# Gathered down and up rows alternate one by one through eight slots of the arena, and the second layer's modulation is computed inside the first layer

### Which function is being tuned?

```python
def peer_ffn(h, w_q, sub_keys, down, up):
    ...
        q = (xb @ w_q).reshape(n, PEER_HEADS, 2, PEER_DHALF)
        s = jnp.einsum('thpk,pnk->thpn', q, sub_keys).astype(jnp.float32)
        s_top, i_top = lax.top_k(s, PEER_TOPK)
        ...
        best_s, best_pos = lax.top_k(cand_s.reshape(n, PEER_HEADS, -1), PEER_TOPK)
        idx = jnp.take_along_axis(cand_i.reshape(n, PEER_HEADS, -1), best_pos, axis=-1)
        gate = jax.nn.softmax(best_s, axis=-1)
        u = jnp.take(down, idx, axis=0)
        act = jax.nn.gelu(jnp.einsum('thkd,td->thk', u, xb))
        v = jnp.take(up, idx, axis=0)
        return jnp.einsum('thk,thkd->td', (gate * act).astype(v.dtype), v)

def first_block(...):
    ...
    for l in range(DEPTH):
        m = jax.nn.silu(c) @ mod_w[l] + mod_b[l]
        sh1, sc1, g1, sh2, sc2, g2 = jnp.split(m[:, None, :], N_MOD, axis=-1)
        h = rms_norm(x, norm1_g[l]) * (1.0 + sc1) + sh1
        ...
            y = multiscale_pool(h, pool_w[o], pool_scale[o])
        x = x + g1 * y
        h2 = rms_norm(x, norm2_g[l]) * (1.0 + sc2) + sh2
        x = x + g2 * peer_ffn(h2, peer_w_q[l], peer_sub_keys[l], peer_down[l], peer_up[l])
```

### What does the change do?

The gather order now takes single picks: first the 16 down picks of block 0, then a down pick of block g and an up pick of block g-1 in turn, and at the end the 16 up picks of block 15. Gather number i uses slot i modulo 8, and all eight slots are in the arena; the ring lends nothing. Six up rows of the last block (`LAST_MIXED`) are weighted and summed on VectorE, not on TensorE. Ten of the twelve parts of the second layer's modulation are computed on TensorE after the up blocks 4 to 13 of the first layer, two after the up blocks 4 and 5 of the second layer, and the weights follow in the ring in that order. On ScalarE the `gelu` of a block stands behind the diagonals of the block before it.

```diff
@@ -30,6 +30,7 @@
 CAP = 64
 PICKS = 128
 GSLOTS = 16
+SLOTS = 8
 BLOCKS = 16
 EXPERTS = 16384
 HALVES = (32, 16, 8, 4, 2, 1)
@@ -86,20 +87,42 @@
+    return [c] if c in HIDDEN[l] else []
+
+
+def gather_order():
+
+    order = [("down", 0, k) for k in range(GSLOTS)]
     for g in range(1, BLOCKS):
-        order += [("down", g), ("up", g - 1)]
-    return order + [("up", BLOCKS - 1)]
-
-
-ORDER = gather_blocks()
-
-
-def block_no(l, kind, g):
-
-    return len(ORDER) * l + ORDER.index((kind, g))
+        for k in range(GSLOTS):
+            order += [("down", g, k), ("up", g - 1, k)]
+    return order + [("up", BLOCKS - 1, k) for k in range(GSLOTS)]
+
+
+ORDER = gather_order()
+PLACE = {pick: i for i, pick in enumerate(ORDER)}
+
+
+LAST_MIXED = (8, 10, 11, 13, 14, 15)
+LAST_UP = tuple(k for k in range(GSLOTS) if k not in LAST_MIXED)
+UPS = GSLOTS * (BLOCKS - 1) + len(LAST_UP)
+
+
+def up_picks(g):
+
+    return range(GSLOTS) if g < BLOCKS - 1 else LAST_UP
+
+
+def up_no(l, g, k):
+
+    return UPS * l + GSLOTS * g + up_picks(g).index(k) + 1
 
 
 def operand(tag, n):
@@ -301,21 +326,21 @@
 
             return w.rearrange("(k p) n -> p k n", p=P)[:, :, c0:c0 + n]
 
-        loads, freed, wat = [], [], {}
+        loads, slots, freed, wat = [], [], [], {}
+        turn = list(range(RING))
+
+        def enter(load, used):
+
+            turn.append(turn.pop(0))
+            slots.append(turn[-1])
+            loads.append(load)
+            freed.append(used)
 
         def stream(tag, aps, used):
 
             wat[tag] = len(loads)
-            loads.extend(aps)
-            freed.extend(used(c) for c in range(len(aps)))
-
-        lent = {}
-
-        def lend(l):
-
-            lent[l] = [len(loads) % RING, (len(loads) + 1) % RING]
-            loads.extend([None, None])
-            freed.extend([("up_used", BLOCKS * GSLOTS * (l + 1))] * 2)
+            for c, ap in enumerate(aps):
+                enter(ap, used(c))
 
         stream("mod0", [kn(a["mod_w"][0], 512 * c, 512) for c in range(4)], lambda c: ("modp", mod_part(0, c, 1) + 1))
         INC = [(512, 512), (0, 512), (1024, 512), (1536, 256)]
@@ -324,13 +349,14 @@
                lambda c: ("modp", mod_part(0, 4 + c, 0) + 1))
         stream("out1", [kn(a["attn_out_w"], 512 * c, 512) for c in range(2)], lambda c: ("pout1", 2 * c + 2))
         stream("wq0", [kn(a["peer_w_q"][0], 512 * c, 512) for c in range(4)], lambda c: ("pq", 2 * c + 2))
-        lend(0)
-        stream("mod1", [kn(a["mod_w"][1], 512 * c, 512) for c in range(12)], lambda c: ("modp", mod_part(1, c, 0) + 1))
+        stream("mod1", [kn(a["mod_w"][1], 512 * c, 512) for c in range(10)], lambda c: ("modp", mod_part(1, c, 0) + 1))
         stream("pool", [a["pool_w"].rearrange("g (k p) e -> p (g k) e", p=P)], lambda c: ("py_pool", 4))
         stream("wq1", [kn(a["peer_w_q"][1], 512 * c, 512) for c in range(4)], lambda c: ("pq", 8 + 2 * c + 2))
-        lend(1)
+        stream("mod1_rest", [kn(a["mod_w"][1], 512 * c, 512) for c in range(10, 12)],
+               lambda c: ("modp", mod_part(1, 10 + c, 0) + 1))
         ZC = [(512 * c, min(512, Z_W - 512 * c)) for c in range(10)]
-        stream("in2", [kn(a["w_in_2"], c0, n) for c0, n in ZC], lambda c: ("pin2", 2 * c + 2))
+        stream("in2", [kn(a["w_in_2"], c0, n) for c0, n in ZC[0:2]], lambda c: ("pin2", 2 * c + 2))
+        stream("in2_rest", [kn(a["w_in_2"], c0, n) for c0, n in ZC[2:]], lambda c: ("pin2", 2 * c + 6))
         stream("w1k", [a["cmp_w1_k_2"].rearrange("(k p) n -> p k n", p=P)], lambda c: ("hid", 1))
         stream("w1v", [a["cmp_w1_v_2"].rearrange("(k p) n -> p k n", p=P)], lambda c: ("hid", 2))
         stream("nsa", [a["w_proj_nsa_2"].rearrange("(k p) n -> p k n", p=P)], lambda c: ("branch", 4))
@@ -339,24 +365,28 @@
 
         def mod_load(l, c):
 
-            return wat["mod1"] + c if l else wat["mod0"] + c if c < 4 else wat["mod0_rest"] + c - 4
+            first = ("mod0", 0) if c < 4 else ("mod0_rest", 4)
+            if l:
+                first = ("mod1", 0) if c < 10 else ("mod1_rest", 10)
+            return wat[first[0]] + c - first[1]
 
         def slot(i):
 
             _, k, n = loads[i].shape
-            return ring[:, i % RING, 0:k * n].rearrange("p (k n) -> p k n", k=k)
+            return ring[:, slots[i], 0:k * n].rearrange("p (k n) -> p k n", k=k)
 
         w_landed = [S[f"w_landed{i}"] for i in range(RING)]
 
         def wait_weight(eng, i):
-            eng.wait_ge(w_landed[i % RING], 16 * sum(loads[j] is not None for j in range(i % RING, i + 1, RING)))
-
-        def gslot(l, k):
-
-            if k < 8:
-                return G_arena[:, k]
-            part = ring[:, lent[l][(k - 8) // 4], 1024 * (k % 4):1024 * (k % 4) + 1024]
-            return part
+            eng.wait_ge(w_landed[slots[i]], 16 * sum(loads[j] is not None and slots[j] == slots[i] for j in range(i + 1)))
+
+        def gslot(kind, g, k):
+
+            return G_arena[:, PLACE[kind, g, k] % SLOTS]
+
+        def wait_gathered(eng, l, kind, g, k):
+            i = PLACE[kind, g, k]
+            eng.wait_ge(S[f"gathered{i % SLOTS}"], 16 * ((len(ORDER) * l + i) // SLOTS + 1))
 
         g_landed = [S[f"g_landed{i}"] for i in range(2)]
 
@@ -500,23 +537,31 @@
             load_weights("mod0_rest", 8)
             load_weights("out1", 2)
             load_weights("wq0", 4)
-            load_weights("mod1", 2)
+            sp.wait_ge(S["pq"], 8)
+            load_mod1_bias(0)
+            load_weights("mod1", 6)
+            sp.wait_ge(S["mod"], mod_part(1, 4, 0))
+            load_mod1_bias(1)
+            for c in range(6, 10):
+                load_weight(mod_load(1, c))
             sp.wait_ge(S["idx_ready"], 8)
             load_gain(2)
-            sp.wait_ge(S["x_peer"], NT)
-            load_mod_bias(1)
-            for i in range(wat["mod1"] + 2, wat["mod1"] + 12):
-                load_weight(i)
             load_gain(3)
+            sp.wait_ge(S["mod"], mod_part(1, 8, 0))
+            load_mod1_bias(2)
             load_weights("pool", 1)
+            load_weight(wat["wq1"])
             load_gain(4)
-            load_weights("wq1", 4)
+            for c in range(1, 4):
+                load_weight(wat["wq1"] + c)
+            sp.wait_ge(S["pq"], 16)
+            load_mod1_bias(2)
+            load_weights("mod1_rest", 2)
             load_weights("in2", 2)
             sp.wait_ge(S["idx_ready"], 16)
             load_gain(5)
             load_gain(6)
-            for i in range(wat["in2"] + 2, wat["in2"] + 10):
-                load_weight(i)
+            load_weights("in2_rest", 8)
             load_weights("w1k", 1)
             load_weights("w1v", 1)
             load_weights("nsa", 1)
@@ -548,23 +593,22 @@
         @block.gpsimd
         def _(pool):
             for l in range(2):
-                for b, (kind, g) in enumerate(ORDER):
+                for i, (kind, g, k) in enumerate(ORDER):
                     t, hh = g // 8, g % 8
-                    table = a[kind]
-                    if kind == "down":
+                    if kind == "down" and k == 0:
                         pool.wait_ge(S["idx_ready"], 8 * l + g // 2 + 1)
-                    for k in range(GSLOTS):
-                        if b == 0 and k >= 8 and k % 4 == 0:
-                            pool.wait_ge(S["pq"], 8 * l + 2 * ((k - 8) // 4) + 2)
-                        if b:
-                            before, of = ORDER[b - 1]
-                            pool.wait_ge(S[before + "_used"], GSLOTS * (BLOCKS * l + of) + k + 1)
-                        elif l:
-                            pool.wait_ge(S["up_used"], GSLOTS * BLOCKS * l)
-                        pool.indirect_dma_start(
-                            out=gslot(l, k), out_offset=None, in_=table,
-                            in_offset=bass.IndirectOffsetOnAxis(ap=idx_all[:, t, 16 * hh + k:16 * hh + k + 1], axis=0)).then_inc(
-                            S[f"gathered{k}"], 16)
+                    if i >= SLOTS:
+                        before, of, j = ORDER[i - SLOTS]
+                        if before == "down":
+                            pool.wait_ge(S["down_used"], GSLOTS * (BLOCKS * l + of) + j + 1)
+                        else:
+                            pool.wait_ge(S["up_used"], up_no(l, of, j))
+                    elif l and i == 0:
+                        pool.wait_ge(S["x_peer"], NT * l)
+                    pool.indirect_dma_start(
+                        out=gslot(kind, g, k), out_offset=None, in_=a[kind],
+                        in_offset=bass.IndirectOffsetOnAxis(ap=idx_all[:, t, 16 * hh + k:16 * hh + k + 1], axis=0)).then_inc(
+                        S[f"gathered{i % SLOTS}"], 16)
 
 
         @block.scalar
@@ -704,27 +752,30 @@
                 def diagonals(g):
                     t, hh = g // 8, g % 8
                     act_.wait_ge(S["peer_w"], BLOCKS * l + g + 1)
-                    for k in range(GSLOTS):
```

(178 more changed lines are left out.)

### What does the profiler show before the change?

One profiled execution on the slowest core, in us unless ns is written; L12 is line 12 of the kernel. 1 busy time (PEld: TensorE's weight loads), 2 busy tenths in 40 slices (PEclk: granted clock), 3 DMA queues, 4 the chain that ended last, 5 costly groups with the idle time before them and its releaser, 6 DMA issues.

```text
span 2854.5 us, 21674 instructions
## 1 busy us (share of the span) xinstructions
PE 2229.1 (78%) x7751; PEld 1112.4 (39%) x7751; DVE 1174.4 (41%) x2823; ACT 500.8 (18%) x1080; POOL 1029.5 (36%) x1028
## 2 busy tenths in 40 slices
PE   6998847677668687947678667779876889999997
PEld 2463823233223232913233223334445444344333
DVE  1241556766766402566776665310253330011101
ACT  2131111112111112111112111120133010000011
POOL 0000357777777710467777777700000000000000
PEclk8958978888888898978888888889966889999999
DMA  8414589999999968589999999934410069999996
GB/s 323 164 72 148 189 313 402 409 409 409 405 408 409 408 234 308 188 323 396 408 409 407 405 409 409 409 138 161 157 37 0 0 241 393 394 395 393 393 394 238
DMA packets 292267, 864.07 MB, mean 303 GB/s; under 512 B 19368, under 2 KB 26664, under 8 KB 291904
## 3 DMA queue, kind: packets, MB, share of 16 engines
q0 software_dynamic: 147456, 536.94, 47.8%
q1 hardware_dynamic: 144704, 325.73, 30.7%
HBM read 861.54 MB, written 1.05 MB: 302 GB/s over the span
## 4 chain that ended last, share of the span: by engine, by line
PE 58%; DMA 19%; DVE 8%; POOL 6%; ACT 4%; issue 3%; SPq 2%; DVEq 0%; ACTq 0%
PE bank L1705 28%; PE bank L1505 17%; DMA arena<-in_w_up 11%; DMA ring<-in_down,arena 7%; PE bank L1951 5%; POOL ring L564 4%; SPq L537 2%; DVE ring L1075 2%; PE bank L1559 2%; DMA ring<-in_mod_w 2%; POOL arena L564 2%; PE bank L1544 1%; PE bank L1545 1%; PE bank L1610 1%; DVE arena L1075 1%
## 5 line engine op out<-in xcount | busy, mean ns | idle before, releaser
L1705 PE MATMUL bank<-arena 128*128 128x512 f32 x1024 | 511.4, 663 | 400.3 <-ACT arena L711 392.2
L1705 PEld LDWEIGHTS bank<-arena 128*128 128x128 f32 x1024 | 216.6, 215 | 693.6 <-issue 348.6
L1075 DVE SCALAR_TENSOR_TENSOR arena<-arena,h 128x1024 f32<-128x1024 f32 x256 | 312.6, 1226 | 399.7 <-DMA arena<-in_down,arena 391.1
L564 POOL DMA_INDIRECT arena<-in_down,arena x256 | 263.1, 1028 | 560.3 <-DVE arena L1059 482.8
L1705 PE MATMUL bank<-ring,arena 128*128 128x512 f32 x1024 | 444.7, 592 | 0.0
L1075 DVE SCALAR_TENSOR_TENSOR ring<-ring,h 128x1024 f32<-128x1024 f32 x256 | 312.7, 1226 | 17.4 <-DMA ring<-in_down,arena 6.9
L564 POOL DMA_INDIRECT arena<-in_up,arena x256 | 263.2, 1028 | 114.6 <-issue 76.5
L711 ACT ACTIVATE arena<-const,arena 128x128 f32<-128x128 f32 x512 | 195.3, 398 | 578.4 <-PE bank L1705 578.4
L1705 PEld LDWEIGHTS bank<-ring,arena 128*128 128x128 f32 x1024 | 194.6, 190 | 244.9 <-issue 244.9
L564 POOL DMA_INDIRECT ring<-in_down,arena x256 | 260.0, 1016 | 80.1 <-issue 64.3
L564 POOL DMA_INDIRECT ring<-in_up,arena x256 | 243.1, 949 | 79.6 <-issue 76.3
(11 more groups left out here) (380 smaller groups left out, 1960.9 us busy)
## 6 DMA issues: line engine op xcount, KB each, us to landing
ring<-in_w_gate SPq DMA_DIRECT2D x32, 2048.0 KB, 18.0
ring<-in_mod_w SPq DMA_DIRECT2D x24, 2048.0 KB, 16.0
ring<-in_w_up SPq DMA_DIRECT2D x16, 2048.0 KB, 19.2
arena<-in_w_up SPq DMA_DIRECT2D x16, 2048.0 KB, 20.0
ring<-in_w_down SPq DMA_DIRECT2D x16, 2048.0 KB, 14.2
arena<-in_w_down SPq DMA_DIRECT2D x16, 2048.0 KB, 18.9
ring<-in_w_in SPq DMA_DIRECT2D x9, 2048.0 KB, 7.9
ring<-in_peer_w_q SPq DMA_DIRECT2D x8, 2048.0 KB, 8.1
```

The lines of the kernel that those rows point to most:

```text
L564: pool.indirect_dma_start(out=gslot(l, k), out_offset=None, in_=table, in_offset=bass.IndirectOffsetOnAxis(ap=idx_all[:, t, 16 * hh + k:16 ...
L1075: v.scalar_tensor_tensor(out=row, in0=row, scalar=1.0, in1=h[:, t], op0=ALU.mult, op1=ALU.mult, accum_out=act[:, t, 16 * hh + k:16 * hh + ...
L1705: ins = pe.matmul(bank[2 * t + c][:, :], diag[:, k % 4], row[:, 512 * c:512 * c + 512], start=hh == 0 and k == 0, stop=hh == 7 and k == GS ...
```

### How fast was the old version?

| what | number |
|---|---|
| median of three timed runs | 2846.91 us |
| the profiled execution's own time, and its span | 2856.45 us, 2854.5 us |
| TensorE matmul busy, its mean granted clock | 2229.1 us (78% of the span), 0.862 |
| VectorE, ScalarE, GpSimd busy | 1174.4, 500.8, 1029.5 us |
| bytes moved, mean rate | 864.07 MB, 303 GB/s |
| of them by the gathers' queue | 536.94 MB |
| POOL issue of one gather, busy | 0.949 to 1.028 us by group |
| modulation weights: blocks, size, issue to landing | 24, 2048 KB, median 16.0 us |

### Did it help?

The kernel now needs 7.5% more time.

The changed kernel takes 3065.3 us (median of 8 runs, 3052.8 to 3069.29) against 2851.34 us (8 runs) for the kernel before: a ratio of 1.0747, 95% interval 1.073 to 1.0764, so 214 us slower. Forecast were 2930 us, 2850 to 2985: the direction held, the time lies outside the range. The profiled execution took 3057.13 us, its span is 3055.3 us.

What follows compares the result with a forecast made beforehand. The prediction took DMA transfers to bind in the gather stages, at 406 GB/s. It summed 154 + 44 + 25 - 35 - 68 = +120 us, shaded to +83 us, giving 2930 us, range 2850 to 2985.

Steps and rivals of the forecast that it cites:

- The search stops the queue, 11 us for each of fourteen, 154 us: Gather stages: with four down slots, each VectorE top-16 search idles the DMA 11 us; seven searches per layer cost 154 us.
- A gather takes 1.28 us, because the transfers bind: Middle of the first gather stage: DMA runs at 406 GB/s, share 1.02, so a 512 KB gather takes about 1.28 us.
- Shorter tails, 35 us: Layer ends: alternating picks, six mixed on VectorE, end some 15 to 20 us earlier in each layer, saving 35 us.
- The modulation off the path saves 68 us, its loads cost 44 us: Modulation leaves the path, saving 68 us; 28 MB more in gather stages takes 69 us, 25 in idle stretches, costing 44.
- A lowered TensorE clock, 25 us: TensorE: a clock lowered by the search pauses may cost some 25 us more.
- The sum is shaded from +120 to +83 us, since loads may fill more of the idle time: Whole kernel: the summed slowdown of 120 us was lowered to 83 us, as loads may fill more idle DMA time.

### Why was the forecast right in its direction and too low in its size?

The main cause of the slowdown is that VectorE's top-16 search, 16 us long and unchanged, now stops the gathers. Down rows have four of eight slots, GpSimd issues in order, and so every search leaves GpSimd without a slot; in one case it waited 14.75 us, and the transfers fell to 90 GB/s for 8 us and stood at 290 GB/s for 16 us more. With the search cut into 15 pieces between the products, and nothing else altered, the changed kernel took 2893.72 us in place of 3065.3: 172 of the 214 us. The same cut on the kernel before with the alternating order on eight slots gave 195 us (3084.62 us, a single run, to 2889.42 us).

Point by point:

- **The search stops the queue, 11 us for each of fourteen, 154 us.** Right in mechanism, up to a fifth too small in size. One search that was cut out of the trace lost 10.8 us of transfers. Taking the pauses away gave back 172 to 195 us, 12 to 14 us a search. A part that the sum left out lies at each layer's start, where GpSimd waited 29.6 and 29.7 us for a product (19.6 and 17.6 us before).
- **A gather takes 1.28 us, because the transfers bind.** This step failed, and it left out a whole term. It holds for the blocks of before. In the alternating order GpSimd's issue set the pace: 1.39 us a gather on sixteen slots, where GpSimd waited for down products only 37 us longer than before, and that kernel took 2933.65 us where the reasoning by slots alone gave about 2815. An issue that began inside a VectorE product of two SBUF operands ended 0.81 us behind the product, so that it lasted up to 2 us. With the second operand in PSUM the stretched issues all but vanished, and the time fell by 88 us (sixteen slots) and 79 us (eight slots, search in pieces). Some 80 us of the forecast's shortfall of 135 us are this term, as far as it carries over: the changed kernel itself, with its search in one piece, was not run with the operand in PSUM.
- **Shorter tails, 35 us.** Plausible, not shown by itself. The alternating order on eight slots, with the search in pieces and the second operand in PSUM, is 41 us faster than before (2810.44 against 2851.25 us), and neither remedy was tried on the order by blocks. Its trace is 47 us shorter than that of the kernel before: 21 us of them lie behind the last gathers of the two stages (10 and 11 us), 20 inside the stages and 6 ahead of the first. The six picks that the change mixes on VectorE are not in it.
- **The modulation off the path saves 68 us, its loads cost 44 us.** Both terms were about right, and their net was small or nil. Beside the kernel before with the alternating order on eight slots alone, the stretch between the stages falls by 73 us, the two stages grow by 53, and the changed kernel is 19 us faster (3065.3 against 3084.62 us, the latter from one run). With the search in pieces in both, 74 us fall, the stages grow by 81, and the changed kernel is 4 us slower. So the pauses took in some 28 us of the loads (the forecast had 25); and the stages move 34 MB more beside the gathers than before, not 28. The six up rows moved to VectorE are in these differences too and were not tried alone.
- **A lowered TensorE clock, 25 us.** Not seen as a cost, and not tried by itself. The granted clock was 0.62 of full speed, a mean of its levels of 1.2 and 2.4 GHz, in the 16 us behind one search, during which TensorE was busy 8.71 us, having been busy 4.24 of the 8 us before; but the kernel before had 0.60 in 14 us about a search as well, and the mean over the span rose from 0.862 to 0.895.
- **The sum is shaded from +120 to +83 us, since loads may fill more of the idle time.** Nothing in the rows carried that, the pauses took in little more than the sum already had, and it moved the number the wrong way. The sum itself, 2967 us, lay within the range, and still 98 us below the measured time.

The terms as measured: 2851 - 41 (the order with the search in pieces and the operand in PSUM, tails included) + 79 (stretched issues) + 195 (searches) - 19 (modulation and the rest) = 3065 us. Beside the forecast, 79 us were left out, the searches were 41 us too small, the shading took away 37, and the 25 us for the clock did not show; together that is 132 of the 135 us. The terms come from one path of experiments, each on top of the last; in another order they could be split otherwise.

The order by blocks had only 58 stretched issues with the same products because 427 of the 493 issues that began inside a product began in its last 0.23 us. What stays open is why they fall there, and not in the alternating order; no run varied it.

### What carries over to other kernels?

A ring of slots must hold as much work as the longest instruction sequence of its consumer, not the consumer's average, and the time from issue to landing on top. Four slots at 2.56 us between down rows are 10.2 us; less the 6.5 us that the median gather took to land, they leave 3.7 us to set against a 16 us search and one product of 1.2 us. This estimate gives a stop of 13.5 us, and the twelve stops behind the first of each layer were 12.3 to 14.8 us. Eight down slots are 20.5 us, less 7.8 us to land with the tokens in PSUM, which gives a stop of 4.5 us; measured were 4.7 to 6.5 us, again behind the first of each layer. Cutting the search into pieces was worth more (195 us) than eight further slots (151 us, 3084.62 to 2933.65). When an issuing engine needs nearly as long per transfer as the transfer itself (1.24 against 1.28 us here), cost its issues like any other instruction, and look for what stretches them. Read the issue's mean duration in the page: 1.09 us in place of 0.94 was the whole sign of an 80 us loss.

### What did the runs show of the hardware that was not expected?

A VectorE product of two SBUF operands holds up GpSimd's issue of an indirect gather. Of the issues that began 0.05 to 1.09 us into a down product, every one ended 0.78 to 0.83 us behind the product's end: 458 in the kernel before, 407 in the changed one, 379 in the alternating order on sixteen slots. The product's 1.22 us did not change. With one operand in PSUM, 8 and 19 issues were stretched in the two kernels in place of 190 and 173, all of them inside products that still had two SBUF operands, at the same length of the product. The Trainium skill, page "SBUF — State Buffer", section "Who interferes with whom", states that a VectorE instruction with two SBUF inputs contends with a GpSimd instruction that reads SBUF, and that one with at most one SBUF input does not (outside the two-port modes). By that rule this gain is to be expected, for the gather's row indices lie in SBUF, and the runs agree. The same section of the Trainium skill says that `tensor_tensor` was not seen to stall a DMA; this product, a `scalar_tensor_tensor`, did stretch the issue of an indirect gather from 0.94 us to up to 2 us.

Also not expected: eight alternating slots, once neither pauses nor collisions disturb them, kept 407 GB/s and beat sixteen slots with the search in one piece (2810.44 against 2845.87 us).
